# One stage without barriers from the merged branches to the second attention, row block by row block, in a two-block transformer kernel

## What was changed

From the merge of the branches to the end of the MLA attention there is one stage in place of nine. What each engine waits for is now a semaphore of the piece that it needs.

- The last unit but one of branch b is followed by the turn of the first half of the merged columns; the product with w_out runs in halves of the inner dimension (`out_half`), ordered so that row block 0 is complete after five of the eight halves.
- The product with w_out isn't copied out. ACT squares it in PSUM (`out_norm`), DVE scales it from PSUM and adds it to `xs` (`add_out`), one row block after the other. The second norm (`sum_norm`, `scale_sum`) also goes by row block, with g_attn as a row.
- Each row block is turned, and its c_q and c_kv units follow at once. The order of the second layer's w_in is c_q, c_kv with k_r, then v_s; the chunks of q_s and k_s come last and are multiplied in slices of 24 matmuls for each head in the MLA attention. Slots are given by hand; the 288-column chunk is put in `extra`.
- The angles move to DVE's queue before the splits of branch a and b, Sin to ACT's queue behind the gates. k_r is rotated before w_uq, the pairs of q heads one by one in the attention.
- The stick scores z, their absolute value and its exponential move out of the attention into the stick stage, ahead of the Ln. ACT now takes the absolute value itself (Abs, then Exp with scale -1).
- The two rows (post_norm_w, g_attn) are loaded by POOL when branch a is done.

The core of the diff:

```diff
+        w_out_at = len(plan)
+        stream(head_rows("w_out"), 0, 2, free=3)
+        stream(head_rows("w_out"), BANK, 2)
+        slot_user[6] = slot_user[7] = plan[w_out_at - 1].done
+        stream(w_in2, 0, 2, QR, slots=(1, 3), free=3)
+        stream(w_in2, QR, 3, KVR + 32, slots=(6, 7))
+        stream(w_in2, QR + KVR + 32 + 2 * BANK, 2, slots=(2, 4))
+        stream(pk_rows("w_uq_2", QR // P), 0, 8, 96 * HEADS, QR // P, split=False, slots=(0, None))
+        stream(pk_rows("w_ukv_2", KVR // P), 0, 10, P * HEADS, KVR // P, split=False, slots=(1, None))
+        stream(w_in2, QR + KVR + 32, 2, slots=(3, 5))
+        stream(w_in2, QR + KVR + 32 + BANK, 2, slots=(2, 4))
...
+            for t, unit in enumerate(prod.tm_units()):
+                prod.bank_free()
+                prod.part(c, unit, (obt_r, obt_low_r), prod.u, 0, KD)
+                prod.unit_done()
+                if t == 0:
+                    pe.wait_ge(S["merged"], 2)
+                    turn_merged(0)
...
+            pe.wait_ge(S["lows"], 7)
+            out_half(0, 0)
+            pe.wait_ge(S["merged"], 4)
+            turn_merged(1)
+            out_half(1, 0)
+            out_half(2, 0)
+            pe.wait_ge(S["lows"], 9)
+            out_half(0, 1)
+            out_half(1, 1)
+            out_half(3, 0)
+            out_half(2, 1)
+            out_half(3, 1)
...
+            out_norm(0)
+            sum_norm(0)
+            out_norm(1)
+            high_rows(0)
+            sum_norm(1)
+            high_rows(1)
+            moves.split(block2_at + 2)
...
+            add_out(0)
+            scale_sum(0)
+            add_out(1)
+            low_rows(0)
+            scale_sum(1)
+            low_rows(1)
...
+            for t in range(NT):
+                pe.wait_ge(S["u_scaled"], t + 1)
...
+                pe.wait_ge(S["lows"], 9 + 2 * t + 2)
+                go(cq_w, cq_unit[t])
+                go(ckv_w, ckv_unit[t])
+            go(ckv_w, prod.fm_units(1, 96, at=KVR - 64)[0])
+            go(v_w, v_unit[0])
...
+            def between(i):
+                if i == 4:
+                    pe.wait_ge(S["moved1"], (plan[Q_SB].first) // 2 + 1)
+                if i == 6:
+                    pe.wait_ge(S["moved0"], (plan[Q_SB].first + 1) // 2 + 1)
+                prod.slice(ht_parts2, i % 4, 4, 6)
...
+            for h in range(HEADS):
+                act.wait_ge(S["scores_read"], 2 * HEADS + h + 1)
+                act_step(nc.scalar.activation(stick(h, 1), stick(h, 0), ACT.Abs))
+                nc.scalar.activation(stick(h, 1), stick(h, 1), ACT.Exp, scale=-1.0).then_inc(S["exps"], 1)
+            for h in range(HEADS):
+                act.wait_ge(S["exps"], 2 * HEADS + h + 1)
+                nc.scalar.activation(stick(h, 1), stick(h, 1), ACT.Ln, bias=con("small")[:, 2:3]).then_inc(S["exps"], 1)
```

More of the change, by code:

```diff
@@ L271, in chunk, with bank_free, part @@
+            def bank_free(self, ahead=0):
+                u = self.u + ahead
+                if u >= 8:
+                    self.pe.wait_ge(S[f"moved{u % 2}"], (u - 8) // 2 + 1)
+            def part(self, c, unit, a, u, j0, j1):
+                r0, rows, width, lhs, rhs = unit
+                if c.split:
+                    high, low = (f.rearrange("p (k n) -> p k n", k=c.k) for f in (high_flat(c), low_flat(c, REAL)))
                     terms = ((high, a[0]), (high, a[1]), (low, a[0]))
@@ L285, in chunk, with unit_done @@
-                assert self.u == c.done
-                self.g += 1
+                for j in range(j0, j1):
+                    for i, (w, x) in enumerate(terms):
+                        self.last = self.pe.matmul(ps[r0:r0 + rows, bank_of(u), 0:width], lhs(w, x, j), rhs(w, x, j),
+                                                   start=(j == 0 and i == 0), stop=(j == c.k - 1 and i == len(terms) - 1))
+            def unit_done(self):
+                self.last.then_inc(S["unit"], 1)
+                self.u += 1
@@ L1116, in block2_act @@
[L1116 to L1123 removed]
+            act.wait_ge(S["moved0"], (W_IN2 + 2) // 2 + 1)
+            act.wait_ge(S["moved1"], (W_IN2 + 3) // 2 + 1)
+            norm_act(act, cq, [(0, QR)], row_junk)
```

430 lines of the change are left out of this document (257 added, 173 removed).

## What the kernel has to compute

```python
# the end of the first layer
merged = sigmoid(gate_a) * y_a + sigmoid(gate_b) * y_b        # 256 x 1024
h = x + rmsnorm(merged @ w_out, post_norm_w)
# the second layer up to its attentions
u = rmsnorm_2(h, g_attn)
c_q, c_kv, k_r, q_s, k_s, v_s = split(u @ w_in)              # 384, 256, 32, 512, 512, 512 columns
q  = rmsnorm_2(c_q, g_cq) @ w_uq                              # 8 heads x (64 + 32)
kv = rmsnorm_2(c_kv, g_ckv) @ w_ukv                           # 8 heads x (64 + 64)
k_rope, q_rope = apply_rope(k_r), apply_rope(q[..., 64:])
o_m = softmax(causal(q k^T)) v_m                              # the latent (MLA) attention
z = (q_s k_s^T) / 8                                           # the stick-breaking attention
log_not = where(strict, log_sigmoid(-z), 0)
after = reverse_cumsum(log_not) - log_not
o_s = exp(where(strict, log_sigmoid(z) + after, -inf)) v_s
h = h + [rmsnorm_2(o_m), rmsnorm_2(o_s)] @ w_o
h = h + moe(rmsnorm_2(h, g_moe)); ...                         # 32 experts, 12 MB of weights each
```

## The kernel as it stood

| what | us |
|---|---|
| median of 3 runs (lowest, highest) | 1751.35 (1748.13, 1753.94) |
| the profiled execution, its own time | 1751.72 |
| its span, first to last instruction | 1749.8 |
| PE busy | 1554.6 (89% of the span) |
| DVE busy | 557.3 (32%) |
| ACT busy | 423.6 (24%) |
| POOL busy | 97.1 (6%) |
| share of the chain that ended last: DMA / PE / DVE | 39% / 18% / 2% |

### One profiled run, no edit

How to read it: one execution, slowest core, us unless ns; L and a number is a source line. 1 busy time by engine, 2 the same in 40 slices (tenths; PEclk the granted TensorE clock), 3 DMA queues, 4 the chain that set the end, 5 groups by cost and what they waited for, 6 DMA issues and landing times.

```text
span 1749.8 us, 24477 instructions
## 1 busy us (share of the span) xinstructions
PE 1554.6 (89%) x10051; PEld 908.8 (52%) x10051; DVE 557.3 (32%) x947; ACT 423.6 (24%) x634; POOL 97.1 (6%) x103
## 2 busy tenths in 40 slices
PE   3997997999768688799999999999999999999996
PEld 3975996878557465434444333333333343434345
DVE  4347476544444466511111111111111111111015
ACT  4244355453232052211111111010101010101015
POOL 2014003600000011100000000000000000000000
PEclk9998998999889758899999999999999999999998
DMA  6550450045322206459999999999999999999990
GB/s 211 191 193 14 133 193 2 3 147 194 120 97 100 96 32 239 190 210 429 429 428 429 428 429 428 429 428 429 428 429 428 429 428 429 428 429 428 429 417 33
DMA packets 67684, 497.97 MB, mean 285 GB/s; under 512 B 4496, under 2 KB 6560, under 8 KB 41424
## 3 DMA queue, kind: packets, MB, share of 16 engines
q1 hardware_dynamic: 66336, 494.14, 69.2%
q0 software_dynamic: 1296, 3.08, 0.6%
HBM read 496.15 MB, written 1.05 MB: 284 GB/s over the span
## 4 chain that ended last, share of the span: by engine, by line
DMA 39%; PE 18%; DVE 2%; issue 0%; ACT 0%; SPq 0%; DVEq 0%
DMA ring<-in_w_gu_dram 39%; PE ps L1356 10%; PE ps L1376 3%; PE ps L281 2%; PE ps L1614 1%; PE ps L1384 1%; PE ps L1343 1%; PE ps L1426 0%; PE ps L1370 0%; DVE ring_r L362 0%; PE ps L1349 0%; DVE fm_r L474 0%; DVE ht L450 0%; DVE va L1497 0%; PE ps L1365 0%
## 5 line engine op out<-in xcount | busy, mean ns | idle before, releaser
L1356 PE MATMUL ps<-ring,zb 128*64 128x512 f32 x2080 | 463.7, 595 | 43.3 <-DMA ring<-in_w_gu_dram 43.3
L1356 PEld LDWEIGHTS ps<-ring,zb 128*64 128x64 f32 x2080 | 144.8, 137 | 343.1 <-issue 247.6
L1376 PE MATMUL ps<-ring,extra 128*64 128x512 f32 x1056 | 236.0, 600 | 0.0
L1589 DVE TENSOR_SCALAR extra<-ps 128x512 f32<-128x512 f32 x33 | 22.8, 692 | 587.5 <-PE ps L1356 587.5
L281 PE MATMUL ps<-ht_r,ring_r 128*128 128x256 f32 (+1 forms) x912 | 166.6, 285 | 8.5 <-POOLq L111 8.1
L362 DVE TENSOR_TENSOR ring_r<-ring,ring_r 128x4096 fp32r<-128x4096 f32 (+2 forms) x29 | 125.3, 4323 | 137.1 <-ACT ring_r L352 136.9
L281 PEld LDWEIGHTS ps<-ht_r,ring_r 128*128 128x128 f32 (+1 forms) x912 | 143.8, 193 | 8.9 <-POOLq L111 8.4
L352 ACT ACTIVATE ring_r<-ring 128x4096 fp32r<-128x4096 f32 (+2 forms) x33 | 117.2, 3553 | 128.5 <-DMA ring<-in_w_in_dram 83.7
L1376 PEld LDWEIGHTS ps<-ring,extra 128*64 128x64 f32 x1056 | 73.5, 138 | 139.1 <-issue 139.1
L1484 ACT ACTIVATE extra<-extra 128x512 f32<-128x512 f32 x33 | 20.8, 631 | 476.1 <-DVE extra L1589 476.1
L1343 PEld LDWEIGHTS ps<-pick_s,fm 128*128 128x128 bf16 x1632 | 101.2, 165 | 27.5 <-issue 27.5
(11 more groups left out here) (427 smaller groups left out, 1700.3 us busy)
## 6 DMA issues: line engine op xcount, KB each, us to landing
ring<-in_w_gu_dram SPq DMA_DIRECT2D x130, 2048.0 KB, 24.6
ring<-in_w_dn_dram SPq DMA_DIRECT2D x66, 2048.0 KB, 20.7
ring<-in_w_in_dram SPq DMA_DIRECT2D x23, 2048.0 KB, 9.5
ring<-in_w_branch_a_dram SPq DMA_DIRECT2D x2, 2048.0 KB, 8.3
ring<-in_w_branch_b_dram SPq DMA_DIRECT2D x2, 2048.0 KB, 7.8
ring<-in_w_out_dram SPq DMA_DIRECT2D x2, 2048.0 KB, 9.6
ring<-in_w_o_dram SPq DMA_DIRECT2D x2, 2048.0 KB, 8.8
ring<-in_w_ple_gate_dram SPq DMA_DIRECT2D x2, 2048.0 KB, 24.8
```

Of the source, the lines that this page charges most:

```text
L1356: last = pe.matmul(ps[64 * (n % 2):64 * (n % 2) + CAP, 4 + n // 2, :], xst[:, k, :], rows[k % 2][:, BANK * n:BANK * n + BANK], start=False ...
L1376: last = pe.matmul(ps[64 * n:64 * n + CAP, 6, :], act_t[:, j, 64 * c:64 * c + CAP], ring[:, 4 + c, D * j + BANK * n:D * j + BANK * n + BAN ...
L1589: nc.vector.tensor_scalar(glu, ps[:, 4, :], 7.0, None, ALU.min).then_inc(S["glu"], 1)
```

## Measured

Change in run time: -2.8%.

| what | before | after |
|---|---|---|
| median of 4 runs (lowest, highest), us | 1751.73 (1748.13, 1753.94) | 1698.63 (1697.42, 1702.6) |
| the profiled execution, its own time | 1751.72 | 1697.42 |
| its span | 1749.8 | 1695.6 |
| PE busy | 1554.6 | 1525.8 |

The ratio is 0.972, with a 95% interval from 0.9696 to 0.9743. So single medians are compared here only where 5 us don't matter. Everything finer is read from the lengths of stages.

The account below looks back on a forecast made before the run. The prediction took the expert-weight DMA stream to bound the end, its start set by the barrier behind the stick stage. Terms 3.7 + 13.4 + 33.0 + 9.0 + 1.4 - 9.9 = 50.6 us less gave 1700.7, range 1692 to 1714.

Parts of the forecast that it names:

- start of w_out: Start of the w_out product: 3.7 us gained, as half the columns are turned already and half the low parts suffice.
- w_out to second w_in: From w_out to the first product of the second w_in: 43.7 us before, 30.3 after, 13.4 gained.
- second w_in to w_uq: From second w_in to w_uq: 67.4 us before, 34.4 after, 33.0 gained; eight units of q_s and k_s leave.
- w_uq to attention: w_uq, w_ukv and rotation: 36.9 us before, 27.9 after, 9.0 gained, including 2.0 for a new wait.
- attention: MLA attention: 41.5 us before, 40.1 after, 1.4 gained, carrying 23 us of projections if the clock rises to 1.00.
- stick stage: Stage behind the attention: 26.1 us before, 36.0 after, 9.9 lost, with bounds 9.0 and 11.3.
- the dearer switch: ACT table switch at 2.66 us with drain: two exposed loads would cost 2.8 more in all, ending at 1703.5.
- over 40 us: Sign of being wrong: the stick stage, forecast at 36.0 us, lasts over 40 us.
- Nothing behind the barrier changes: Behind the stick stage's barrier all stays as it is, so the end moves one to one with that barrier.
- Rival 1: Row blocks don't overlap; norm, turn and product go one after the other: 14 us more, 1715; chance 0.09.
- Rivals 2 and 3: 2: attention stays at 1.2 GHz, 1733, chance 0.06. 3: whole new stage at the low level, 1811, chance 0.03.
- Rival 4: The end doesn't follow, the expert stream being held behind the barrier: time stays near 1751; chance 0.01.

Follow-up runs that it names:

- experiment 6: Changed kernel with DVE's low parts of row block 0 put ahead of the sum of row block 1: 1703.21 us, ratio 0.9724 to the kernel before.
- experiment 3: Changed kernel with its two row blocks made one after the other behind w_out: 1707.8 us, ratio 0.9774 to the kernel before.
- experiment 1: Changed kernel with slicing undone: q_s and k_s projected whole ahead of the attention, z back inside it: 1712.0 us, ratio 0.9809 to the kernel before.
- Experiment 2: Changed kernel with q_s and k_s projected whole ahead of the attention, z kept in the stick stage: 1708.9 us, ratio 0.9773 to the kernel before.
- 8: Unsliced kernel of experiment 1 with three unneeded 128-column matmuls (filler) ahead of each head's z: 1709.05 us, ratio 0.9775 to the kernel before.
- Experiment 4: Changed kernel with unneeded matmuls (filler) where PE waits in the stick stage: 1695.86 us, ratio 0.971 to the kernel before.
- experiment 5: Changed kernel run again, unaltered, in a later group of runs: median 1706.57 us, ratio 0.9741 to the kernel before.
- experiment 7: Version with the stick-stage filler of Experiment 4, plus the strict mask on the two diagonal blocks alone: 1692.14 us, ratio 0.9687 to the kernel before.

## Review

### Why the prediction was right, and which terms were off

The forecast was 1700.7 for the median and 1701.1 for the profiled execution; measured were 1698.63 and 1697.42. By the terms, each from the rows of both kernels:

| term | forecast | measured | from |
|---|---|---|---|
| upstream of the first load of w_out | 0 | 4.4 | 424.38, 419.95 |
| start of w_out (from that load) | 3.7 | 4.1 | 37.3, 33.2 |
| w_out to second w_in | 13.4 | 13.6 | 43.7, 30.1 |
| second w_in to w_uq | 33.0 | 33.2 | 67.4, 34.1 |
| w_uq to attention | 9.0 | 9.7 | 36.9, 27.2 |
| attention | 1.4 | 1.9 | 41.5, 39.6 |
| stick stage | -9.9 | -14.6 | 26.1, 40.7 |
| sum, to the loads of expert 0 | 50.6 | 52.2 | 677.28, 625.06 |
| behind them | 0 | 2.0 | span 54.2 |

*The five terms up to the attention* held to 0.7 us each. The mechanisms are there as well, as far as runs test them: PE waits for the low parts of row block 0 in DVE's queue (experiment 6), the blocks overlap (experiment 3), and a new wait of 1.71 us (2.0 forecast) stands inside w_ukv, for the copies behind the split of k_s.

*Start of w_out* was right in size for a partly wrong reason. I took the last low part as fixed at 453.7; it came at 446.6, 26.6 us behind the load and not 29.3. The last chunk landed 2.7 us sooner: from its issue to ACT's split it is 7.7 us (430.83 to 438.51) in place of 10.4 (435.26 to 445.63). It is now read by head rows, which I had only as "up to 2 us earlier" among the shifts; no run tests that this is the cause. PE's last branch product then became what the merge waited for (DVE 2.27 us, to 450.2).

*Attention*: rounds 4.53 us (4.58 forecast), clock 1.00. That the clock would rise I took from the first attention. Experiments 1, 2 and 8 show on what it hung. Without slices PE is at the 1.2 GHz level behind the first wait, of 1.45 and 1.69 us, and mostly stays there, in experiment 1 although it is busy 34.55 of 36 us. With the slices it has no such wait, with the filler none over 0.8, and it keeps 2.4 GHz. The Trainium skill (TensorE: Matmul & The Clock Gate, section "HAM oscillation — how this bites in real kernels") tells of a kernel whose bursts of matmuls, with a long wait between each two, start cold every time. The traces of experiments 1 and 2 agree in that the low clock came with the waits (0.58, 0.63); that it then stays low with PE nearly always busy is more than that. I used it as a rule against the slices; it speaks for them, since slices fill the waits.

*Stick stage* is the term that was mis-sized: 14.6 us lost, not 9.9, outside the 9.0 to 11.3 that I had given as bounds. Its first part was nearly right: the first Ln ended 11.4 us behind the barrier (12.0 forecast), and POOL's first mask came 12.2 us in, 8.6 later than before. The table load took 1.28 us and Ln began 0.01 behind it, so the dearer switch that the prediction quotes isn't seen here. What I had not priced is the clock. The output products (48 instructions, from 613.31 to 623.7) took 10.4 us at 0.50. Before they took 5.5 at 0.98, and with the filler 5.6. The clock, back at 1.00 in 605 to 610, fell again behind small waits of 0.72 and 1.21 us. Experiment 4 gives 4.9 us of the stage back with filler. Experiment 2 shows the term without this fall: with the same code in this stage, a wait of 9.63 us for the mask and nearly the same small waits, the output products ran at 1.00 and the stage took 36.64, 10.5 more than before and inside my bounds. In the seven other traces of changed kernels without filler in this stage the clock fell in these products. So the term missed by the clock alone, and the waits make its fall likely but not certain; what decides it stays open. The prediction named "over 40 us" as a sign of being wrong here, and 40.7 is that.

*Nothing behind the barrier changes* was off by 2.0 us: w_o began cold (29.49, not 27.79), and the router's stage took 57.04 in place of 61.25, which is no property of the program (62.04 for the same one in experiment 5).

So the 1697.42 of the profiled execution is 3.7 below the forecast: 4.4 us of luck upstream, 2.0 behind the barrier (4.2 gained in the router's stage, most of it chance, 1.7 lost in w_o, the rest in small parts), 2.0 from the other terms together, less 4.7 in the stick stage. That the total came out so near is luck in part. Freed of it, the gain is about 46 us; the trace of experiment 5, which has the upstream length of the kernel before, shows 44.6. The second group's median, 1706.57, has less of that luck.

*Rivals.* Rival 1 would have cost 10.4 us, not 14. Rivals 2 and 3 didn't come; the fall of the clock that they describe came in the attention when the slices were taken out. Rival 4 is excluded by the end that followed.

### What to carry to other kernels

When work of ACT or DVE is moved to where PE waits for it, price the products behind the wait at both clocks: here they took 5.5 or 10.4 us. Work put into the waits of an attention that is bound by handovers can pay twice, for what it hides and for the clock that it keeps; the clock alone was worth 7.1 us here, net of the filler that kept it. And compare stages by their lengths before medians are trusted: two places of unchanged code made 10 us of difference between runs of one program.

### What the runs showed of the hardware that was not expected

DVE's softplus step takes 0.56 us before POOL's first mask, 1.24 beside the first two masks and 0.77 beside the later ones, while the subtraction behind it stays at 0.56. The timelines of DVE and of POOL in the changed kernel:

```profile
595.83 0.56 DVE L1308 SCALAR_TENSOR_TENSOR ring<-ring 128x384 f32<-128x384 f32 x1 [6.65 <-ACT ring L1223]
596.42 0.56 DVE L1310 TENSOR_TENSOR ring<-ring 128x384 f32<-128x384 f32 x1
597.02 1.24 DVE L1308 SCALAR_TENSOR_TENSOR ring<-ring 128x384 f32<-128x384 f32 x1
598.29 0.56 DVE L1310 TENSOR_TENSOR ring<-ring 128x384 f32<-128x384 f32 x1
```

```profile
596.48 1.36 POOL L1076 TENSOR_TENSOR ring<-ring,cst 128x384 f32<-128x384 f32 x1 [8.65 <-DVE ring L1308]
598.33 1.38 POOL L1076 TENSOR_TENSOR ring<-ring,cst 128x384 f32<-128x384 f32 x1 [0.49 <-DVE ring L1308]
```

The slow step starts at 597.02 while POOL's mask runs to 597.84, and ends at 598.26; from the end of the mask it has 0.42 us left. The kernel before shows the same, larger: there the step begins at 654.26, two masks run from 654.71 to 656.66, and the step ends at 657.08, again 0.42 us behind them:

```profile
654.26 2.82 DVE L1216 SCALAR_TENSOR_TENSOR ring<-ring 128x384 f32<-128x384 f32 x1
```

These two masks took 0.98 us each, while a mask that starts beside DVE's subtraction takes 1.36 to 1.38; so POOL is held up as well. The Trainium skill (SBUF — State Buffer, section "Who interferes with whom") says that a DVE instruction with two inputs in SBUF contends with a GpSimd instruction that reads SBUF, and that this contention is an exclusive lock. The rows agree with a lock, and with smaller masks (experiment 7) the step's mean fell from 859 to 656 ns. In the changed kernel's steady rounds the three follow one another: 0.56 us of subtraction, some 0.9 for the rest of the mask, 0.42 for the rest of the softplus step, which makes the 1.87 us a head. That sum is an estimate from these rows.
